# Narrow gate products, a carried state summed in PSUM, and a mixer step with lags, in a layer on eight Trainium2 cores

**Trace summary.** The page is one execution under the profiler, slowest core; times in us unless marked ns, Lnnn a source line. Parts: engine busy times, 40 slices in busy tenths (PEclk is TensorE's granted clock), DMA queues, the critical chain, the costliest instruction groups (busy, mean ns, idle before and its releaser), DMA issues. The chain is left out here.

```text
span 2463.1 us, 36932 instructions; the slowest of 8 cores (2360.2 to 2463.1 us)
## 1 busy us (share of the span) xinstructions
PE 1552.5 (63%) x9878; PEld 779.0 (32%) x9878; DVE 1122.0 (46%) x2610; ACT 912.7 (37%) x1562; POOL 788.3 (32%) x1016
## 2 busy tenths in 40 slices
PE   0576767688765768576765504887778878787000
PEld 0343333344432434233333202333333434343000
DVE  1466655677754656566654320222212222222567
ACT  3456564556532545344433201222222222222112
POOL 1111110223231323223133133545444545453325
PEclk9888887899987888888888756989988999999555
DMA  6256665565776686866799429869998686685997
GB/s 162 81 118 139 138 158 122 129 133 134 138 112 69 118 106 110 84 105 96 93 98 135 65 82 278 232 197 236 256 241 223 167 219 165 180 220 174 311 323 302
DMA packets 112534, 397.07 MB, mean 161 GB/s; under 512 B 43756, under 2 KB 44805, under 8 KB 101584
## 3 DMA queue, kind: packets, MB, share of 16 engines
q0 software_dynamic: 59424, 249.49, 48.1%
q1 hardware_dynamic: 43696, 120.06, 17.2%
q10 hardware_dynamic: 9216, 25.17, 6.3%
HBM read 677.16 MB, written 159.42 MB: 340 GB/s over the span
## 5 line engine op out<-in xcount | busy, mean ns | idle before, releaser
L1432 PE MATMUL pf<-wgu,xsT 128*128 128x512 bf16 x760 | 203.6, 416 | 132.1 <-DMA wgu<-wgu_bf,woff_i 67.0
L961 DVE SCALAR_TENSOR_TENSOR cacc<-pre,cw,cacc 128x512 f32<-128x512 f32 x288 | 216.4, 751 | 23.0 <-issue 2.3
L1458 PE MATMUL pf<-wdn,hidT 128*128 128x512 bf16 x760 | 188.6, 393 | 26.1 <-DVE hidT L1572 21.8
L427 PE MATMUL pf<-xT,wqk 128*128 128x512 bf16 x768 | 195.5, 400 | 9.7 <-issue 7.8
L1484 ACT COPY xsT<-ptr 128x1024 bf16<-128x1024 bf16 x95 | 96.2, 1012 | 281.3 <-PE ptr L1421 189.9
L1360 POOL DMA_INDIRECT wdn<-w_dn,woff_i x95 | 94.3, 992 | 305.7 <-PE pf L1458 229.4
L1440 PE MATMUL pf<-wgu,xsT 128*128 128x512 bf16 x760 | 184.8, 387 | 0.0
L353 POOL TENSOR_SCALAR ssh<-ssh 128x1 f32<-128x1 f32 x32 | 7.2, 225 | 528.0 <-ACT junk_h L807 528.0
L1572 DVE COPY hidT<-ptr 128x512 bf16<-128x512 bf16 x95 | 40.2, 424 | 279.9 <-PE ptr L1447 205.3
L579 PE MATMUL pf<-wout,yT 128*128 128x512 bf16 x512 | 141.3, 438 | 41.5 <-ACT yT L786 27.3
L1479 ACT ACTIVATE eg<-pf 128x512 f32<-128x512 f32 x95 | 56.7, 597 | 292.0 <-PE pf L1432 240.6
(11 more groups left out here) (261 smaller groups left out, 3302.2 us busy)
## 6 DMA issues: line engine op xcount, KB each, us to landing
wgu_bf<-w_gu POOLq DMA_DIRECT2D x128, 512.0 KB
yc<-ytok SPq DMA_DIRECT2D x64, 512.0 KB, 18.8
xb<-x_pre SPq DMA_DIRECT2D x32, 512.0 KB, 6.0
xb<-x_main SPq DMA_DIRECT2D x32, 512.0 KB, 4.8
h1b<-x_main SPq DMA_DIRECT2D x32, 512.0 KB
h1buf<-h1b ACTq DMA_DIRECT2D x32, 512.0 KB
hp<-h1buf SPq DMA_DIRECT2D x24, 512.0 KB, 13.7
out<-hp POOLq DMA_DIRECT2D x24, 512.0 KB, 8.2
```

What stands on the lines that cost most here:

```text
L427: ins = e.matmul(out=Bq[k % 2][:], lhsT=wqk[:, kc, ch * 128:(ch + 1) * 128], rhs=xT[h % 3][:, kc, :], start=(kc == 0), stop=(kc == 7))
L961: e.scalar_tensor_tensor(out=ca[:], in0=p[:, t:t + 512], scalar=cw[:, t, ch:ch + 1], in1=ca[:], op0=ALU.mult, op1=ALU.add).then_inc(s["con ...
L1432: ins = e.matmul(out=pf[w][:], lhsT=xsT[w][:, kc, :], rhs=wb[:, kc * 1024:kc * 1024 + 512], start=(kc == 0), stop=(kc == 7))
L1458: ins = e.matmul(out=pf[4 + hf][:], lhsT=hidT[t % 2][:, fc * 128:(fc + 1) * 128], rhs=wb[:, fc * 1024 + hf * 512:fc * 1024 + (hf + 1) * 51 ...
```

**Old kernel.**

| | us |
|---|---|
| runs of the kernel before | 2415.34, 2464.39, 2412.42 |
| median | 2415.34 |
| time of the profiled execution | 2464.39 |
| span of the profiled core, core 1 | 2463.1 |
| span of the shortest core, core 5 | 2360.2 |
| pre steps from T = 0 to 27, core 1 | 118 to 411 |
| main steps from T = 42 to 62, core 1 | 708 to 1362 |
| experts' part and last norm, core 1 | 1468 to 2463 |

**Reference program.**

```python
qk = silu(causal_depthwise_conv(qk, conv_qk)); q, k = split(qk); log_f = log_sigmoid(f_pre)
def step(carry, inp):                       # mLSTM, four heads of 128
    c_st, n_st, m_st = carry
    bcum = cumsum(log_f); w_state = b_last - bcum + i_pre
    m_new = maximum(b_last + m_st, max(w_state))
    decay = exp(b_last + m_st - m_new); ws = exp(w_state - m_new)
    c_new = decay * c_st + einsum('l,lv,ld->vd', ws, v, k)
    n_new = decay * n_st + einsum('l,ld->d', ws, k)
    ...
y_m = head_rms(sigmoid(o_pre) * h_m) * g_out
y_g = head_rms(gelu(u_g) * (w_spatial @ rms_norm(gelu(v_g)) + b_spatial)) * g_gmlp_out
h = h + concat(y_m, y_g) @ w_out            # h1
xn2 = rms_norm(h)                           # xn2t; logits from w_router
h = h + sum over top 2 of 32 experts of weight * expert(xn2)
out = rms_norm(h) * final_g
```

**Patch.** It has four parts. **Gates:** the 16 products of `gate_sums` become 2 (main) or 5 (pre), each with a 128-column f32 operand as weights and 4 to 16 columns moving. A new product `gate_turned` (16 by 128) follows at j = 2 and `gate_spread` moves to j = 3, so the chain is spread over three steps as `gate_scan`, `gate_max` and `gate_out`. The running maximum is kept on all 128 partitions (`mp_sb`), in main groups in 8 steps, in pre groups in one for all 512 tokens. **State:** in pre groups `update` sums four tiles in PSUM and `state` runs once per group; `ktm` and `ve` get a second buffer. **Order:** `update`, `state`, `gt_sum` and `rsy` of a tile move to the start of the next step, and the second norm, with its `rsh`, to two steps later. On POOL the power for `rsy` of T - 1 now comes ahead of `rsh` of T - 2, and both come ahead of `rsv`. Scores are issued before `gmlp_u`, and `numer` before the second projection. **Rest:** the channel order becomes 4 to 7, then 0 to 3, logits go to another bank, and some constants are loaded into buffers that are used only later.

The core of the diff:

```diff
-GATE = ["gsb", "a_tm", "cum", "tot", "amax"] + ["mst"] * 12 + ["rwd0", "rhs_g", "rhs_d", "gb", "e0", "dn0"]
+GATE_PRE = ["gsb", "a_tm", "tot", "amax", "diag", "gmax", "mx", "dec0", "mst", "e0"]
+GATE_MAIN = ["gsb", "a_tm", "cum", "tot", "amax", "diag", "gmax"] + ["mst"] * 8 + ["dec0", "e0", "dn0", "carry"]
...
-            for T in range(NTA + 1):
+            for T in range(NTA + 2):
                 g, j, m = T // 4, T % 4, T - NTP
+                if is_main(T - 1):
+                    e.wait_ge(s["ssy"], 3 * m)
+                    e.wait_ge(s["y"], max(0, 2 * m - 4))
+                    e.tensor_scalar(out=ssy[:, 4:12], in0=ssy[:, 4:12], scalar1=EPS * 64, scalar2=None, op0=ALU.add).then_inc(s["eps"], 1)
+                    n_eps += 1
+                    e.wait_ge(s["eps"], n_eps)
+                    e.tensor_tensor(out=rsy[(m - 1) % 2][:], in0=ssy[:], in1=mhalf[:], op=ALU.pow).then_inc(s["y_rs"], 1)
+                if is_main(T - 2):
+                    e.wait_ge(s["h_sq"], m - 1)
+                    e.wait_ge(s["x2"], m - 2)
+                    rsqrt(rsh[:], ssh[:], 1, EPS * D).then_inc(s["h_rs"], 1)
...
-            def gate_sums(T, h):
+            def gate_sums(h):
                 e.wait_ge(s["spl"], 2 * h + 2)
-                e.wait_ge(s["gate"], gate_step(h, "gsb"))
-                e.wait_ge(s["C32"], 4 * min(T, NTP))
-                e.wait_ge(s["h1"], max(0, 2 * (T - NTP - 1)))
-                e.wait_ge(s["lg"], max(0, T - NTP - 2))
-                for c in range(4):
-                    e.matmul(out=Bo[:, 32 + c * 4:36 + c * 4], lhsT=triu_f[:], rhs=spl[:, c, :], start=True, stop=True)
-                    e.matmul(out=Bo[0:4, 48 + c:49 + c], lhsT=spl[:, c, :], rhs=ones_f[:, 0:1], start=True, stop=True)
-                    e.matmul(out=Bu[0:4, c * 128:(c + 1) * 128], lhsT=gsb[:, c, 0:4], rhs=ident_f[:], start=True, stop=False)
-                    ins = e.matmul(out=Bu[0:4, c * 128:(c + 1) * 128], lhsT=spl[:, c, :], rhs=triu_f[:], start=False, stop=True)
-                ins.then_inc(s["r_pe"], 1)
+                if h:
+                    e.wait_ge(s["gate"], gate_step(h - 1, "gmax"))
+                if h == NPRE - 1:
+                    e.wait_ge(s["q_halo"], 1)
+                lf = spl[:].rearrange("p c h -> p (c h)")
+                e.matmul(out=Bo[:, 32:48], lhsT=triu_f[:], rhs=lf, start=True, stop=(h >= NPRE))
+                if h < NPRE:
+                    for i in range(1, 4):
+                        e.matmul(out=Bo[:, 32 + 4 * i:48], lhsT=ones_f[:], rhs=lf[:, 0:16 - 4 * i], start=False, stop=(i == 3))
+                e.matmul(out=Bo[:, 48:64], lhsT=ones_f[:], rhs=lf, start=True, stop=True).then_inc(s["r_pe"], 1)
+
+            def gate_turned(h):
+                e.wait_ge(s["gate"], gate_step(h, "tot"))
+                e.matmul(out=Bo[0:16, 128:256], lhsT=a_tm[:].rearrange("p c h -> p (c h)"), rhs=ident_f[:], start=True, stop=True).then_inc(s["at_pe"], 1)
 
             def gate_spread(h):
-                e.wait_ge(s["gate"], gate_step(h, "rhs_d"))
-                e.matmul(out=Bo[:, 64:96], lhsT=ones_f[0:4, :], rhs=rhs8[:].rearrange("p c g -> p (c g)"), start=True, stop=True).then_inc(s["gb_pe"], 1)
+                e.wait_ge(s["gate"], gate_step(h, "diag"))
+                e.matmul(out=Bo[:, 64:80], lhsT=ones_f[0:16, :], rhs=diag[:], start=True, stop=True).then_inc(s["gb_pe"], 1)
...
             def update(T):
                 e.wait_ge(s["ktm"], T + 1)
                 e.wait_ge(s["ve"], 2 * T + 2)
-                e.wait_ge(s["C32"], 4 * T)
+                e.wait_ge(s["C32"], states(T))
                 banks = (Bq[0], Bq[1]) if is_main(T) else (Bu, Bv)
+                first, last = is_main(T) or T % 4 == 0, is_main(T) or T % 4 == 3
                 if is_main(T):
                     e.wait_ge(s["q_tap"], chunks_of(T)[-1][0] + 1 if chunks_of(T) else first_chunk(NSUP - 1) + 8)
-                elif T % 4 == 1:
-                    e.wait_ge(s["gate"], gate_step(T // 4 + 1, "amax"))
                 for hp in range(2):
                     for hh in range(2):
                         c = 2 * hp + hh
-                        ins = e.matmul(out=banks[hp][:, hh * 129:(hh + 1) * 129], lhsT=ktm[:, c, :], rhs=ve[:, c, :], start=True, stop=True)
+                        ins = e.matmul(out=banks[hp][:, hh * 129:(hh + 1) * 129], lhsT=ktm[T % 2][:, c, :], rhs=ve[T % 2][:, c, :], start=first and hh == 0, stop=last and hh == 1)
...
+                if 0 < T <= NTA:
+                    update(T - 1)
                 if T + 9 < NTA:
                     x_transposed(T + 9)
+                if T < NTA:
+                    values(T)
                 if main:
                     gmlp_v(T)
+                if now:
+                    project(T, *now[0])
+                if main:
                     e.wait_ge(s["gt"], T - NTP)
                 if T == NTA:
                     e.wait_ge(s["gt"], NT)
+                if g + 1 < NSUP:
+                    if j == 1:
+                        gate_sums(g + 1)
+                    if j == 2:
+                        gate_turned(g + 1)
+                    if j == 3:
+                        gate_spread(g + 1)
+                if j == 3 and g + 2 < NSUP:
+                    gates(g + 2, T)
                 if is_main(T - 3):
                     logits(T - 3)
...
                 if j == 2 and g - 2 >= NPRE:
                     count(g - 2)
...
+                    scores(T)
                     gmlp_u(T)
                     out_gate(T)
-                    scores(T)
                 if is_main(T - 1):
                     y_transposed(T - 1)
+                if main:
+                    numer(T)
                 if len(now) > 1:
                     project(T, *now[1])
-                if main:
-                    numer(T)
                 if is_main(T - 1):
                     project_out(T)
                 if is_main(T - 2):
                     x2_transposed(T - 2)
-                if T < NTA:
-                    update(T)
                 if main:
                     mix(T)
...
+            def gate_max(h):
+                e.wait_ge(s["at_pe"], h + 1)
+                e.wait_ge(s["gb_pe"], h)
+                logits_stored(4 * h - 2)
+                e.tensor_reduce(out=amax[:], in_=Bo[0:16, 128:256], axis=AX.X, op=ALU.max).then_inc(s["gate"], 1)
+                e.wait_ge(s["gate"], gate_step(h, "amax"))
+                e.tensor_scalar(out=diag[:], in0=ident_f[0:16, 0:16], scalar1=amax[:, 0:1], scalar2=None, op0=ALU.mult).then_inc(s["gate"], 1)
...
+            def gate_out(h):
+                at = lambda name: e.wait_ge(s["gate"], gate_step(h, name))
+                e.wait_ge(s["gb_pe"], h + 1)
+                e.wait_ge(s["g_exp"], g_exps(h))
+                logits_stored(4 * h - 1)
...
+                e.tensor_copy(out=gm_sb[:], in_=Bo[:, 64:80].rearrange("p (c h) -> p c h", c=4)).then_inc(s["gate"], 1)
...
+                    e.tensor_tensor(out=mx_sb[:, c, :], in0=mp_sb[:, c, :], in1=gm_sb[:, c, :], op=ALU.max).then_inc(s["gate"], 1)
+                    e.wait_ge(s["gate"], n + 1)
+                    e.tensor_tensor(out=mp_sb[:, c + 1, :], in0=mx_sb[:, c, :], in1=tot_sb[:, c, :], op=ALU.subtract).then_inc(s["gate"], 1)
+                    n += 2
                 e.wait_ge(s["gate"], n)
...
             def state(T):
-                g, j, m = T // 4, T % 4, T - NTP
+                g, j, m = T // 4, (T % 4 if is_main(T) else 0), T - NTP
                 banks = (Bq[0], Bq[1]) if is_main(T) else (Bu, Bv)
-                e.wait_ge(s["C32"], 4 * T)
-                e.wait_ge(s["g_exp"], 3 * g + 2)
+                e.wait_ge(s["C32"], states(T))
...
+                if 0 < T <= NTA and (is_main(T - 1) or T % 4 == 0):
+                    state(T - 1)
+                if is_main(T - 1):
+                    gt_sum(T - 1)
                 if T + 10 < NTA:
                     x_norm(T + 10)
...
+                if last:
+                    silu_mul(*last[-1], T // 4 + 1)
+                if T < NTA:
+                    values(T)
+                if is_main(T - 2):
+                    x2_norm(T - 2)
                 if is_main(T - 3):
                     logits(T - 3)
...
-                if T < NTA:
-                    values(T)
-                if last:
-                    silu_mul(*last[-1], T // 4 + 1)
+                if main:
+                    v_norm(T)
                 if is_main(T - 1):
                     y_out(T - 1)
                 if main:
-                    v_norm(T)
+                    mask(T)
                 if now:
                     conv(*now[0])
-                if main:
-                    mask(T)
                 if main:
                     weigh(T)
                     denominators(T)
                 if len(now) > 1:
                     silu_mul(*now[0], (T + 1) // 4 + 1)
+                if main:
+                    w_sum(T)
+                if len(now) > 1:
```

(7 more changed lines are left out.)

254 lines of the change are left out of this document (134 added, 120 removed).

**Predicted.** Queues waiting for each other, not a full engine, were taken to bound the kernel; -69 - 12 - 67 - 12 - 3 - 3 = -166, rounded to -165, taken off the median gave 2250 us, range 2175 to 2345.

**After the run.** Faster: a run takes 5.7% less time than it did.

The changed kernel took 2293.2 us (median of 5 runs, 2256.06 to 2324.93) against 2415.34 (2392.38 to 2464.39). The ratio is 0.943 with an interval of 0.933 to 0.952, so 4.8 to 6.7% faster. The forecast was 2250, with a range of 2175 to 2345; of the 165 us that it took off the median, 122 came. Three of the five runs of the changed kernel, and some of before, have one die (half of the chip, four cores) slower than the other, which widens the medians; a ratio leaves such runs out, and none is given where too few are left.

What follows compares the result with a forecast made beforehand.

Steps and rivals of the forecast that it cites:

- the wait for `rsh`: Main steps: DVE's `xn2t` of T - 2 newly waits 2.5 us for POOL's `rsh`, made behind `rsy`.
- What bounds the kernel: Whole kernel: no engine is full, queues waiting for each other set the time; main steps are DVE's.
- Gate sums: PE, both halves: 16 products of 6.0 us become five of 1.6 to 2.5 us (pre) or two of about 1.
- The bound by moving columns alone: Gate sums on PE: if only moving columns cost, five products take 0.2 us, the lower bound.
- Pre steps: T = 0 to 27: a group falls from 41.0 to 31.1 us, -69 us over seven groups.
- The lower end of this term: Pre steps, T = 0 to 27: if j = 2 and 3 gained nothing, 7.3 x 7 = 51 us saved.
- Main steps: T = 34 to 62: a group falls from 97.6 to 88.5 us, -67 us over 7.25 groups.
- POOL is not late: Rival, main steps: DVE would not wait, 31 steps each 2.5 us shorter, total 2172 us; chance 0.13.
- Transfers from T = 42 on: Rival: transfers set the pace there, 47 us of saving lost, 2297 us, or 2337 with longer releases; chance 0.22.
- The gates' wait only moves: Rival: DVE waits 3 us for gate products in each of 16 groups, 48 us back, 2298 us; chance 0.10.
- Slower by the clock: Rival, main steps: PE falls to its lower clock after idle stretches, up to 2620 us; chance 0.05.
- The rest: Experts' part and last norm, 995 us on core 1: untouched by the change, priced at nothing.

Runs made afterwards that it cites:

- e1: Changed kernel with POOL making `rsh` of T - 2 ahead of `rsy` of T - 1; median 2308.6 us, no ratio given.
- e8: Changed kernel with the second convolution of a main step moved behind `gt_sum` on DVE; median 2295.6 us, ratio 0.959.
- e5: Changed kernel without the sum over four tiles in PSUM, `state` run for every pre tile; median 2309.4 us, ratio 0.960.
- e2: Changed kernel with `gate_in` ahead of the second norm on DVE, on its own semaphore; median 2277.9 us, ratio 0.951.
- e10: e8 and e2 together, plus ACT's square sum for `rsh` ahead of the silu's tanh; median 2257.9 us, no ratio given.
- e4: Changed kernel with all token scatters issued after the last main step; median 2347.4 us, no ratio given.
- e7: Changed kernel with the 66 expert-weight converts from T = 42 on issued after the last main step; median 2558.6 us, no ratio given.
- e11: e10 with a group's scatters spread, two in each of four steps instead of eight in one; median 2244.8 us, ratio 0.932.
- e3: Changed kernel with the edits of both e1 and e2; median 2279.2 us, ratio 0.953.

**Why the prediction held, and where it missed.**

The time lies inside the range, 43 us above the forecast: 122 us were saved where 165 were summed. That the two profiled executions differ by 173 a core, close to the 165, is luck, as the one of before was long. The times of the pre steps and the wait for `rsh` came nearly as told; the main steps were priced too well, before T = 42 by 10 of 30 us and from there on, by the later executions, by 25 or more of 48. Point by point:

**What bounds the kernel.** Queues that wait for each other, yes: e1 and e8 show how a wait taken from one queue reappears on the next.

**Gate sums.** The five products were priced at 1.6 to 2.5 us and measured 1.2, below the lower end: the estimate of 0.3 at full clock was too high, they took 0.23 each (granted clock 1.00 in 147.50 to 148.70). The bound by moving columns alone, 0.2, was farther off: the products of 4, 8, 12 and 16 columns follow each other at the same pace. That the weights are the price, as the prediction says, is the likely reading, but no run varies them. The Trainium skill's four passes (FP8 and Floating Point Precision, TensorE Precision Notes) would by the moving columns alone have made all five all but free; the 147.53 and 148.34 rows speak against reading it so.

**Pre steps.** 8.4, 6.6 and 7.0 in the rows above against 9.1, 6.8 and 6.8 in the forecast, and with j = 0 from 8.2 to 11.2 on core 7, where 8.4 stood. The mean over T = 0 to 27 and eight cores is 31.9 a group where 31.1 stood; so it was -64 and not -67. That `state` is off the loop, e5 confirms. The lower end of this term is mis-summed: with nothing gained at j = 2 and 3 the step with gate sums alone gives 6.8 x 7 = 48, not 7.3 x 7.

**Main steps.** The term that was mis-sized is the group, 88.5. On core 7 T = 34 to 37 took 419.96 to 512.23, 92.3 us, of 21.7, 26.3, 22.5 and 21.8; the next took 97.1. The wait for `rsh` had its forecast size, although the 4.15 us that it was reckoned from run to the start of `y_out`; the power ended at 515.53, 3.9 after the sum's start. But the group was summed as DVE's rows plus that one wait. With j = 3 this missed 2.4 us; e2 took 2.5 off that step by ending PE's wait for `gsb`, but nothing off the next one with j = 3; with j = 0 it missed a second wait of 2.5 us, of `gt_sum` for ACT (row 470.86), and 0.6 us net; with j = 1 0.6. In T = 32 to 41 the saving was 20 and not 30. From T = 42 on the same term was carried forward; 22 us of its 48 or less remain.

**The rivals.** *POOL is not late* fell: the wait is there. Its price was wrong too: 78 us were put on 31 waits of 2.5, and e10, which removes them, gains half of that in the quiet steps, as `rsv`, ACT's squares and `project_out` are late next. *Transfers from T = 42 on* is not refuted. The table's -43 of -48 speaks against it, but the later executions leave 16 to 22 us for everything from T = 42 on, and the median, 2293, lies beside that rival's 2297. What lengthens the stage is first of all its scatters, 54 to 64 us (e4); what the converts add, which the rival names, e7 leaves open. *The gates' wait only moves* came true in small in the pre steps: DVE waits 1.4 to 2.6 us a group for the products up to T = 27, less than the 3 supposed; in main steps DVE waits nothing for them, and the wait stands at another place, PE's for `gsb`. *Slower by the clock* did not happen: idle stretches of 6 us are followed by eight rows at half clock (3.40 and 3.57 us), as happened before, but the granted clock over steps 42 to 62 is 0.87, within the 0.84 and 0.88 of the earlier trace rows. Sets of eight that took 2.9 us or more stand in 23 of the first 31 main steps on core 7 and in 21 of 31 on core 1 before. The Trainium skill (TensorE: Matmul & The Clock Gate, HAM oscillation) describes a loop that is cold again after each idle gap; the trace agrees with the drop behind a gap, as in the row at 453.12, and the step never became PE's own.

**The rest.** Nothing was given to the experts' part; its -20 us are not the change's, as its code is the same. The -10 ahead of it I can't attribute: with the scatters and converts at their old place the stretch was 130 to 137 us.

**What to carry to other kernels.**

Compare the profiled execution with others of its kernel before laying a stage's difference to a change. A wait that a reorder adds has the size that the rows of before give it, but its removal is worth only the distance to the next late engine; here 2.5 us a step in the rows were 1.2 to 1.4 in time. When a helper engine makes several small factors in one queue, look at the work that lies over the whole chain; their order hardly mattered here. Cost small dependent rows and narrow products by the nearest row and not by width, and look for the burst (eight scatters in one step) before the sum of traffic.

**What was not expected of the hardware.**

A power of 12 columns on POOL took 2.3 to 3.4 us, with medians of 2.31 in the changed kernel, 2.83 in e8 to e11 and 3.28 in e1 and e3; of one column it took 0.57 to 1.67, for the same operation and shape. Eight token scatters in a group stretched a stage of 501 us, equal to 2 us on all cores, to 553 to 574, with DVE idle up to 25.9 us for a late release; after the loop they took 1.2 us each on POOL's queue, so the 48 moved there fill 59 of the 111 us by which that stretch grew. Two scatters a step left almost none of those late releases.
